# Index queries between the key units, and band and index attention jobs in turn, in a streaming encoder step on eight cores

## The chip, the cores and the metric

The kernel runs on the eight cores of one Trainium2 chip. Every core runs the same program on its own part of the sequence and the cores exchange nothing. The time is device microseconds of the slowest core. A comparison takes several runs of both kernels on one chip; a page of the profile shows one execution on its slowest core, here core 6. Five engines work side by side, each through its own list of instructions in program order: TensorE (PE; PEld are its weight loads), VectorE (DVE), ScalarE (ACT), GpSimd (POOL) and SyncE (SP), which issues most of the DMAs. They meet at semaphores.

## The reference: what is computed

Two layers of an encoder step. Layer 0 makes one input projection for two groups of heads: A, attention in which an indexer picks the keys, and B, attention over a band of chunks with a learned bias. Layer 1 is a sliding window. Each layer ends in an output projection and a SwiGLU feed-forward part. Cut to what matters here:

```python
aq, ak, av, iq, ik, iw, bq, bk, bv = split_cols(rmsnorm(x) @ w_in, EVEN_SIZES)   # all rotary / normed as needed
score[t, s] = sum_h iw[t, h] * relu(iq[t, h] . ik[s])        # 8 index heads, masked to admissible chunks
out_a = softmax(aq . ak[top 256 of score]) . av              # A: the best 256 keys of every query
out_b = softmax(bq . bk[own and 8 chunks back] + bias) . bv  # B
x = x + concat(out_a, out_b) @ w_out;  x = x + swiglu(rmsnorm(x))
```

All in fp32. The outputs are the frames of both request groups and the new rows of the caches.

## The kernel before

**Tiles.** A core owns one tile of 128 queries (`OWN`, slot 7) and recomputes the tile ahead of it (`HALO`, slot 6), whose results layer 1 needs. The index keys come from all eight slots of 128 tokens. fp32 products are made as three products of high and low parts: every weight chunk lands in `raw` (a ring of four), ScalarE copies the high part to `w_hi` (`split_hi`, L401), and GpSimd, for some chunks together with VectorE, subtracts it to `w_lo` (`split_lo`, `split_lo_rest`, L406). A chunk is `shared` when GpSimd takes five eighths and VectorE the rest. A new chunk can go into a place of the ring when the chunk four before it is used up (`chunk_used`).

**Projection of layer 0.** `UNITS[0]` is a list of units (weight group, slot), written out by hand, and all engines walk through it in this order. A unit is eight k-tiles of three matmuls (L671 to L673). The order is: index keys with the A keys and values (ikv, 328 columns, chunks 0 and 1) of slots 0 to 7, index queries (iq, 512 columns, chunks 2 and 3) of slots 7 and 6, band keys (bk, chunks 4 and 5) of slots 2 to 7, band values (bv, chunks 6 and 7), then bq and aq. Tokens come in four pairs of slots: `first_hi` (ScalarE) and `first_lo` (VectorE) make the parts of the activations, `first_squares` and `first_acc` the squares, and `token_sums` on TensorE sums them behind the first unit of each pair. For a unit ScalarE squares the heads (`squares`), VectorE sums them (`sums`), GpSimd makes the factors (`rstd`), VectorE norms and rotates (`finish`), TensorE transposes two units later (`turn`), ScalarE or VectorE stores the transposed tile.

**Index scores.** 32 products `PIECES` (a head, a tile, a half of the keys) are set between the k-tiles of units 12 and 13. ScalarE takes the relu, VectorE adds to `score` (`weigh`). Then the 256 best are found by a search for the bound, bit by bit: `SEARCH` lists VectorE's items (a bit is count, reached, bound; `finals_of` makes the mask), and ScalarE does half of the own tile's search (`OWN_SEARCH`, `own_items`). `ITEMS_AFTER` and `OWN_AFTER` say how many items follow which unit, `ITEMS_PER_STEP` and `OWN_PER_STEP` how many follow a step of the attention.

**Attention of layer 0.** `PLANS[0]` lists four jobs of four steps, two heads a step: band own, band halo, index halo, index own. In a step TensorE makes the logits (L746), VectorE adds the mask and takes the maximum (`mask_logits`, L1631), ScalarE exponentiates (L1066), TensorE transposes (L774), ScalarE copies (L1082), TensorE multiplies by the values (L791), two steps behind. Band heads add a tile that GpSimd makes of mask and bias (`biased`, L1259 and L1260; 16 heads, buffers `added`). Ahead of index halo the halo search has to be done, ahead of index own all of it. The logits lie in a ring `L`: four places of 640 columns for band heads, three of 1024 for index heads; a job of the other kind waits until the last heads of the job before it are transposed (`wait_logits_free`). The four chunks of output weights are tied to steps:

```python
        def out_chunk_at(layer, n):

            k = n - PLANS[0].first[2]
```

so chunk k of them is split at step 8 + k: on ScalarE behind the exponentials of the step, on GpSimd behind the bias of the step and the low half of the heads' output (`out_lo`).

Behind the attention come the output projection and the feed-forward part of layer 0 and all of layer 1; the change doesn't touch their code, but for one wait of the output projection.

Of the kernel before, what the change touches and what calls it, by code (L numbers as in the profile page):

```python
# [64 lines left out]
UNITS = [[(g, s) for g, x in enumerate(EVEN_GROUPS) for s in unit_slots(0, x[0])],  # L65
# [5 lines left out]
def first_unit(layer, g):  # L71
    return min(u for u, x in enumerate(UNITS[layer]) if x[0] == g)

# [13 lines left out]
for _l in range(2):  # L87
# [13 lines left out]
PIECES = [(t, h + (g ^ swap), 512 * g, min(512, P * (TILE_SLOT[t] + 1) - 512 * g)) for t in range(2) for swap in range(2)  # L101
          for h in range(0, 8, 2) for g in range(2)]
FIRST_PIECE_UNIT = 12


def pieces_in(u, k=None):
    n = 16 * (u - FIRST_PIECE_UNIT)
    if not 0 <= n < len(PIECES):
        return range(0)
    return range(n, n + 16) if k is None else range(n + 2 * k, n + 2 * k + 2)  # L110
# [19 lines left out]
SEARCH += bits_of(1, False, range(15, 8, -1)) + [("merge", 0, None)] + bits_of(1, False, range(8, -1, -1)) + finals_of(1)  # L130
# [3 lines left out]
ITEMS_AFTER = {12: 4, 13: 4, 14: 6, 15: 3, **{u: 10 for u in range(16, 22)}, 22: 3, 23: 3, 24: 3}  # L134
ITEMS_PER_STEP = 5
# [3 lines left out]
OWN_AFTER = {13: 1, 14: 1, 15: 1, **{u: 2 for u in range(16, 22)}, 22: 3}  # L139
OWN_PER_STEP = 1  # L140
# [47 lines left out]
PLANS = [Plan([Job("B", 0), Job("B", 1), Job("A", 1), Job("A", 0)], 1, 2), Plan([Job("C", 0), Job("C", 1)], 2, 3)]  # L188


def build(nc, a):
    ctx = ExitStack()
    with ctx:
# [58 lines left out]
        x_acc = z("x_acc", [P, KT // 2, 2 * P], 102)  # L252
# [3 lines left out]
        kT_b, iqT, ikT = z("kT_b", [P, 4, B_SLOTS, P], 64), z("iqT", [P, 2, 4, P], 76), z("ikT", [P, SLOTS * P], 80)  # L256
# [9 lines left out]
        added = [z(f"added{i}", [P, 640], kb) for i, kb in enumerate((102, 76, 58, 55, 104.5))]  # L266
# [4 lines left out]
        own_flags, own_signs = z("own_flags", [P, 1024], 112, mybir.dt.uint8), z("own_signs", [P, 512], 112, I32)  # L271
        halo_signs = z("halo_signs", [P, 512], 12, I32)
# [84 lines left out]

        def added_of(m):

            return added[m] if m < 5 else added[(3, 4, 0)[m % 3]]  # L360

        def wait_logits_free(eng, plan, n, h):

            job, s = plan.jobs[plan.steps[n][0]], asem[0]
            m, b_heads = 2 * n + h, 2 * plan.first[2]
# [43 lines left out]
        def shared(i):  # L409

            return i < 2 or 4 <= i < 8 or i >= UP[0]
# [494 lines left out]
        def _(act):  # L906
# [8 lines left out]
            def first_squares(c):  # L915
                if c:
                    act.wait_ge(tok_acc, c)
# [1015 lines left out]
```

## Time and profile before

| what | us |
|---|---|
| median of 3 runs | 799.86 (799.38 to 801.75) |
| profiled execution, its own time | 798.77 |
| span of its slowest core (6); of all cores | 797.0; 783.1 to 797.0 |
| TensorE busy in the span | 709.8 (89%) |
| VectorE, POOL, ACT busy | 508.7, 495.3, 412.6 |
| layer 0: projection | 16.3 to 195 |
| layer 0: attention | 196 to 307 |
| layer 0: output projection and feed-forward part | 307 to 523 |
| layer 1 | 523 to 797 |

The profiled execution's time exceeds the span by the launch and the end around it, 1.8 us, and lies 1.1 us below the median. The granted clock is given as a share of 2.4 GHz; 0.5 is the level of 1.2 GHz.

### The profile page before, as it was taken

How to read it: one execution, taken by the hardware profiler on the slowest of the kernel's cores; microseconds unless marked ns; L12 is line 12 of the kernel's file. 1: busy time of each engine (PE TensorE's matmuls, PEld its weight loads, DVE VectorE, ACT ScalarE, POOL GpSimd, SP SyncE). 2: the span in 40 equal slices, each digit the busy share in tenths (PEclk: the TensorE clock that was granted, in tenths of full speed). 3: DMA queues.
4: the chain of work that ended last, by engine and by line, in shares of the span. 5: the costliest groups of instructions: out<-in, count | busy, mean ns of one | idle time of the engine just before them, and what ended most of it. 6: DMA issues, size and time to landing. Idle time of an engine off the chain costs nothing.

```text
span 797.0 us, 12117 instructions; the slowest of 8 cores (783.1 to 797.0 us)
## 1 busy us (share of the span) xinstructions
PE 709.8 (89%) x4402; PEld 602.0 (76%) x4402; DVE 508.7 (64%) x1032; ACT 412.6 (52%) x688; POOL 495.3 (62%) x508
## 2 busy tenths in 40 slices
PE   1986999999889599899999999988665979999998
PEld 1984746887556368688888888877444979999998
DVE  3764487998877932856666645463754468778642
ACT  5722455774799564544453444451675345555442
POOL 3578512537854600778888788776334277889884
PEclk9998999999899799899999999998776778889999
DMA  8925800017002101645545445563112055656582
GB/s 227 293 118 154 285 1 1 27 57 267 1 19 90 53 2 29 213 176 185 207 163 178 146 146 184 200 211 112 38 70 105 5 190 213 226 213 215 186 253 69
DMA packets 21627, 110.09 MB, mean 138 GB/s; under 512 B 2880, under 2 KB 5184, under 8 KB 12480
## 3 DMA queue, kind: packets, MB, share of 16 engines
q1 hardware_dynamic: 19552, 107.68, 40.1%
q10 hardware_dynamic: 2016, 1.64, 0.6%
q8 instruction: 35, 0.57, 0.3%
q14 instruction: 24, 0.20, 0.1%
HBM read 107.02 MB, written 2.29 MB: 137 GB/s over the span
## 4 chain that ended last, share of the span: by engine, by line
PE 72%; ACT 8%; DVE 7%; issue 3%; POOL 2%; DVEq 0%; POOLq 0%; ACTq 0%
PE bank L822 14%; PE s_banks L822 13%; PE bank L823 6%; PE s_banks L823 6%; PE s_banks L671 4%; PE s_banks L673 4%; PE s_banks L672 4%; PE s_banks L746 3%; PE bank L791 3%; ACT w_hi L401 3%; PE bank L650 2%; PE bank L774 2%; PE s_banks L821 2%; ACT PT L1082 2%; PE bank L821 1%
## 5 line engine op out<-in xcount | busy, mean ns | idle before, releaser
L406 POOL TENSOR_TENSOR w_lo<-raw,w_hi 128x320 fp32r<-128x320 f32 (+5 forms) x328 | 364.2, 1138 | 162.4 <-ACT w_hi L401 161.8
L401 ACT ACTIVATE w_hi<-raw 128x2048 fp32r<-128x2048 f32 (+3 forms) x102 | 175.4, 1719 | 173.9 <-PE s_banks L821 77.0
L822 PE MATMUL s_banks<-xg_hl,w_hi 128*128 128x512 f32 (+1 forms) x420 | 139.8, 389 | 9.3 <-DVE x L1666 9.3
L406 DVE TENSOR_TENSOR w_lo<-raw,w_hi 128x768 fp32r<-128x768 f32 (+5 forms) x92 | 107.4, 1168 | 57.5 <-ACT w_hi L401 57.5
L823 PE MATMUL s_banks<-xg_hl,w_lo 128*128 128x256 f32 (+1 forms) x420 | 112.3, 267 | 0.0
L822 PE MATMUL bank<-h_hl,w_hi 128*128 128x512 f32 (+1 forms) x336 | 103.7, 372 | 0.0
L822 PEld LDWEIGHTS s_banks<-xg_hl,w_hi 128*128 128x128 f32 x420 | 85.0, 202 | 18.3 <-issue 9.8
L671 PE MATMUL s_banks<-w_hi,act_hi 128*128 128x512 f32 (+1 forms) x192 | 75.3, 392 | 21.7 <-POOL w_lo L406 21.5
L823 PE MATMUL bank<-h_hl,w_lo 128*128 128x256 f32 (+1 forms) x336 | 87.0, 259 | 0.0
L823 PEld LDWEIGHTS s_banks<-xg_hl,w_lo 128*128 128x128 f32 x420 | 85.6, 204 | 1.3
L672 PE MATMUL s_banks<-w_hi,act_lo 128*128 128x512 f32 (+1 forms) x192 | 71.8, 374 | 0.0
L673 PE MATMUL s_banks<-w_lo,act_hi 128*128 128x512 f32 (+1 forms) x192 | 71.8, 374 | 0.0
L822 PEld LDWEIGHTS bank<-h_hl,w_hi 128*128 128x128 f32 x336 | 63.2, 188 | 7.5
L671 PEld LDWEIGHTS s_banks<-w_hi,act_hi 128*128 128x128 f32 x192 | 37.8, 197 | 37.1 <-issue 27.3
L823 PEld LDWEIGHTS bank<-h_hl,w_lo 128*128 128x128 f32 x336 | 63.9, 190 | 0.4
L822 PE MATMUL bank<-xg_hl,w_hi 128*128 128x512 f32 (+1 forms) x196 | 63.7, 382 | 0.0
L823 PE MATMUL bank<-xg_hl,w_lo 128*128 128x256 f32 (+1 forms) x196 | 51.6, 263 | 0.0
L1210 POOL TENSOR_SCALAR head_rstd<-head_ss,tok_eps 128x8 f32<-128x8 f32 (+2 forms) x24 | 8.1, 337 | 64.6 <-DVE head_ss L1402 63.9
L1365 DVE TENSOR_SCALAR_CACHE_REDUCE flags<-score,ranking 128x896 bf16<-128x896 int16 (+2 forms) x40 | 46.9, 1172 | 1.3
L1082 ACT ACTIVATE PT<-bank 128x512 f32<-128x512 f32 (+1 forms) x72 | 33.7, 541 | 17.0 <-PE bank L774 16.8
L822 PEld LDWEIGHTS bank<-xg_hl,w_hi 128*128 128x128 f32 x196 | 38.6, 197 | 3.9
L673 PEld LDWEIGHTS s_banks<-w_lo,act_hi 128*128 128x128 f32 x192 | 37.4, 195 | 5.4
(207 smaller groups left out, 1477.5 us busy)
## 6 DMA issues: line engine op xcount, KB each, us to landing
raw<-in_w SPq DMA_DIRECT2D x66, 1024.0 KB, 5.8
raw<-in_w SPq DMA_DIRECT2D x32, 704.0 KB, 4.4
x_stage<-in_x_slots SPq DMA_DIRECT2D x8, 512.0 KB, 7.1
raw<-in_w SPq DMA_DIRECT2D x2, 656.0 KB, 11.0
consts<-in_consts SPq DMA_DIRECT2D x1, 1033.5 KB, 14.2
bias<-in_bias SPq DMA_DIRECT2D x1, 1028.0 KB, 7.6
score<-in_a_mask SPq DMA_DIRECT2D x1, 1024.0 KB, 6.2
kT_b<-in_cache_b_kT SPq DMA_DIRECT2D x1, 1024.0 KB, 10.9
```

The source lines that it names most:

```text
L401: act.activation(w_hi[i % RING][:, 0:w], raw[i % RING][:, 0:w], ACT.Copy).then_inc(hi_made, 1)
L406: return eng.tensor_tensor(w_lo[i % RING][:, c0:c1], raw[i % RING][:, c0:c1], w_hi[i % RING][:, c0:c1].bitcast(F32), ALU.subtract)
L671: pe.matmul(out, x_hi(k), hi, start=(k == 0), stop=False)
L672: pe.matmul(out, x_lo(k), hi, start=False, stop=False)
L673: mm = pe.matmul(out, x_hi(k), lo, start=False, stop=(k == KT - 1))
L746: mm = pe.matmul(dst[:, c:c + w], query(job, pair, r), keys(job, pair, r, c // P, w), start=True, stop=True)
L791: mm = pe.matmul(bank(6)[64 * half:64 * half + 64, P * place_:P * place_ + q], values(job, pair, half, b), PT[:, c:c + q], start=(b == 0), ...
L821: return pe.matmul(out[:, 0:2 * n], hi, x_hl[:, :, 0:n], start=False, stop=True)
L822: pe.matmul(out[:, 0:2 * n], hi, x_hl[:, :, 0:n], start=first, stop=False)
L823: return pe.matmul(out[:, 0:n], lo, x_hl[:, 0, 0:n], start=False, stop=False)
L1082: act.activation(dst, src, ACT.Copy).then_inc(s.pt_out, 1)
L1365: ins = dve.tensor_scalar(flags, src, b_, None, ALU.is_ge, ALU.add, accum_out=at_least[:, ts])
```

## The change

Units. `KEYS_FIRST` puts index keys of slots 6 and 7 first, then index queries of 7 and 6, then index keys of slots 0 to 5; the rest follows as before. The pairs of slots are loaded in the order 3, 0, 1, 2 (`PAIR_ORDER`). The query weights (chunks 2 and 3) are now loaded behind the constants and ahead of the third pair, become shared, and are split at units 0 and 1; chunks 4 and 5 are split around the last key unit (unit 9), chunks 6 and 7 two units later. The squares are summed in place.

Scores. The pieces are ordered by key half: the first half of the keys, for both tiles, lies in unit 10, the second half in unit 12. The numbers of search items behind each unit and step change.

Attention. The jobs come in the order band own, index halo, band halo, index own. Band heads keep their numbers (`band_head`), and two more `added` buffers are used.

```diff
+PAIR_ORDER = [3, 0, 1, 2]
+KEYS_FIRST = [(0, HALO), (0, OWN), (1, OWN), (1, HALO)] + [(0, s) for s in range(HALO)]
+UNITS = [KEYS_FIRST + [(g, s) for g, x in enumerate(EVEN_GROUPS) if g > 1 for s in unit_slots(0, x[0])],
...
+PIECES = [(t, h + ((t + swap) % 2), 0, 512) for h in range(0, 8, 2) for swap in range(2) for t in range(2)]
+PIECES += [(t, h, 512, P * (TILE_SLOT[t] + 1) - 512) for t in range(2) for h in range(8)]
+PIECE_UNITS = (last_unit(0, 0) + 1, last_unit(0, 0) + 3)
...
-ITEMS_AFTER = {12: 4, 13: 4, 14: 6, 15: 3, **{u: 10 for u in range(16, 22)}, 22: 3, 23: 3, 24: 3}
-ITEMS_PER_STEP = 5
+ITEMS_AFTER = {12: 8, 13: 5, 14: 5, 15: 5, **{u: 10 for u in range(16, 22)}, 22: 3, 23: 3, 24: 3}
+STEP_ITEMS = [7, 4, 4, 0]
...
-OWN_AFTER = {13: 1, 14: 1, 15: 1, **{u: 2 for u in range(16, 22)}, 22: 3}
-OWN_PER_STEP = 1
+OWN_AFTER = {13: 2, 14: 1, 15: 1, **{u: 3 - u % 2 for u in range(16, 22)}, 22: 2}
+OWN_PER_STEP = 2
...
-PLANS = [Plan([Job("B", 0), Job("B", 1), Job("A", 1), Job("A", 0)], 1, 2), Plan([Job("C", 0), Job("C", 1)], 2, 3)]
+PLANS = [Plan([Job("B", 0), Job("A", 1), Job("B", 1), Job("A", 0)], 1, 2), Plan([Job("C", 0), Job("C", 1)], 2, 3)]
...
+        ADDED = (0, 1, 2, 3, 4, 0, 3, 4, 5, 6, 5, 6, 3, 5, 6, 3)
...
         def shared(i):
-            return i < 2 or 4 <= i < 8 or i >= UP[0]
+            return i < 8 or i >= UP[0]
...
         def split_in_projection(split, eng, layer, u, before):
             g = UNITS[layer][u][0]
+            last = u == last_unit(layer, g) and (layer or g != 1)
+            if layer == 0 and u == last_unit(0, 0) + 2:
+                g, last = 1, True
...
@@ SyncE @@
             for dst, src in CONSTS:
                 sp.dma_start(dst, src).then_inc(const_in, 16)
+            load_chunk(sp, 2)
+            load_chunk(sp, 3)
             load_x(2)
...
@@ ScalarE, ahead of the projection @@
             first_squares(0)
             first_hi(1)
-            first_squares(1)
-            first_hi(2)
+            split_hi(act, 2)
+            split_hi(act, 3)
...
@@ GpSimd, project @@
                     rstd(layer, u)
-                    if layer == 0 and 4 <= u < 8:
-                        i, half = divmod(u, 2)
-                        w = CHUNKS[i] // 2
-                        ins = lo_part(pool, i, w * half, w * half + w)
-                        if half:
-                            ins.then_inc(lo_made, 1)
+                    if layer == 0 and u < 2:
+                        split_lo(pool, 2 + u)
...
@@ GpSimd, add_bias @@
                         elif m >= 5:
-                            pool.wait_ge(s.logit, m - 4 if m == 5 else m - 2)
+                            last_use = max([x for x in range(m) if ADDED[x] == ADDED[m]], default=7)
+                            if m == 9:
+                                pool.wait_ge(topk_step, HALO_ITEMS)
+                            pool.wait_ge(s.logit, last_use + 1 + (8 if last_use >= 8 else 0))
+                        if ADDED[m] == 3 and m >= 8:
+                            pool.wait_ge(s.pv_mm, plan.first[2])
...
@@ VectorE, first_acc @@
-                dve.tensor_tensor(x_acc[:], x_sq[:, 0:KT // 2, :], x_sq[:, KT // 2:KT, :], ALU.add).then_inc(tok_acc, 1)
+                half = x_sq[:, 0:KT // 2, :]
+                dve.tensor_tensor(half, half, x_sq[:, KT // 2:KT, :], ALU.add).then_inc(tok_acc, 1)
...
@@ VectorE, attention @@
-                        for j, done in ((2, HALO_ITEMS), (3, len(SEARCH))):
+                        for j, done in ((1, HALO_ITEMS), (3, len(SEARCH))):
```

## Rows read from the trace of the kernel before

**Rows 1.** Busy time by stretch: us, engines (instructions), granted clock, DMA share, GB/s

```profile
16.30:34.00 17.70, 17.43 (x110) 16.89 (x110) 12.40 (x30) 15.04 (x29) 11.29 (x15) 1.00 0.97 279
...
28.10:82.60 54.50, 45.59 (x281) 39.77 (x281) 34.02 (x98) 20.85 (x36) 40.43 (x50) 0.94 0.57 186
...
82.60:195.00 112.40, 112.36 (x486) 79.60 (x487) 91.66 (x183) 66.72 (x121) 47.08 (x48) 1.00 0.30 104
```

**Rows 2.** Timeline of TensorE, front: start, us, instruction [idle before, releaser]

```profile
16.34 0.61 PE L671 MATMUL s_banks<-w_hi,act_hi 128*128 128x328 f32 x1 [16.34 <-POOL w_lo L406]
...
28.09 0.31 PE L671 MATMUL s_banks<-w_hi,act_hi 128*128 128x328 f32 x1
...
70.52 0.80 PE L671 MATMUL s_banks<-w_hi,act_hi 128*128 128x512 f32 x1 [5.17 <-POOL w_lo L406]
...
75.94 0.55 PE L637 MATMUL s_banks<-consts,p_out 128*64 128x128 f32 x4
...
76.50 0.47 PE L671 MATMUL s_banks<-w_hi,act_hi 128*128 128x512 f32 x1
...
82.61 0.48 PE L671 MATMUL s_banks<-w_hi,act_hi 128*128 128x512 f32 x1
```

**Rows 3.** Waits of the first 335 us: total us, times, longest

```profile
PE s_banks L637 <- DVE kT_a L1486: 3.7, 2, 2.3
```

**Rows 4.** Timeline of VectorE, attention of layer 0

```profile
197.70 0.82 DVE L1631 CUSTOM_DVE_ANT_0 L<-s_banks,added 128x640 f32<-128x640 f32 x1 [0.94 <-PE s_banks L746]
...
202.41 1.15 DVE L1365 TENSOR_SCALAR_CACHE_REDUCE flags<-score,ranking 128x896 bf16<-128x896 f32 x1
...
204.10 1.15 DVE L1365 TENSOR_SCALAR_CACHE_REDUCE flags<-score,ranking 128x896 bf16<-128x896 f32 x1
...
227.91 2.02 DVE L1388 TENSOR_TENSOR_SCAN mask_cum<-flags 128x896 f32<-128x896 bf16 x1
...
236.62 0.83 DVE L1631 CUSTOM_DVE_ANT_0 L<-s_banks,added 128x640 f32<-128x640 f32 x1 [0.88 <-POOL added L1260]
...
242.47 1.09 DVE L1631 CUSTOM_DVE_ANT_0 L<-s_banks,score 128x896 f32<-128x896 f32 x1 [5.01 <-PE bank L774]
...
259.46 1.08 DVE L1631 CUSTOM_DVE_ANT_0 L<-s_banks,score 128x896 f32<-128x896 f32 x1
...
275.96 1.23 DVE L1631 CUSTOM_DVE_ANT_0 L<-s_banks,score 128x1024 f32<-128x1024 f32 x1
```

**Rows 5.** DMA issues of the first 110 us: count, size, median us to landing

```profile
consts<-in_consts SPq DMA_DIRECT2D x1, 1033.5 KB, 14.2
```

**Rows 6.** Timeline of the DMA queue of SyncE

```profile
5.47 0.98 SPq L572 DMA_DIRECT2D consts<-in_consts  x1
```

**Rows 7.** Timelines of GpSimd and ScalarE, attention of layer 0

```profile
234.52 1.24 POOL L1259 TENSOR_SCALAR added<-band_mask,bias 128x384 f32<-128x384 f32 x1
...
235.72 0.73 POOL L1260 TENSOR_TENSOR added<-band_mask,bias 128x256 f32<-128x256 f32 x1
...
247.71 4.99 POOL L406 TENSOR_TENSOR w_lo<-raw,w_hi 128x512 fp32r<-128x512 f32 x4 [11.25 <-ACT w_hi L401]
...
239.53 0.83 ACT L1066 ACTIVATE L<-L,neg_max 128x640 f32<-128x640 f32 x1
...
245.73 1.90 ACT L401 ACTIVATE w_hi<-raw 128x2048 fp32r<-128x2048 f32 x1
```

**Rows 8.** Timelines of ScalarE, GpSimd and VectorE, front

```profile
28.08 0.35 ACT L944 ACTIVATE v_a<-s_banks,tok_rstd 128x128 f32<-128x128 f32 x1
...
29.64 0.85 POOL L1213 TENSOR_TENSOR head_rstd<-head_rstd,neg_half 128x3 f32<-128x3 f32 x1
...
71.51 6.65 POOL L406 TENSOR_TENSOR w_lo<-raw,w_hi 128x320 fp32r<-128x320 f32 x8
...
31.98 3.98 DVE L1319 SCALAR_TENSOR_TENSOR act_lo<-x_stage,norm_gain,act_hi 128x256 fp32r<-128x256 f32 x8
```

**Rows 9.** Timeline of GpSimd, output projection of layer 0

```profile
325.12 4.51 POOL L406 TENSOR_TENSOR w_lo<-raw,w_hi 128x320 fp32r<-128x320 f32 x4 [1.60 <-ACT w_hi L401]
```

More of the change, by code:

```diff
@@ L356, in logits_of, with band_head @@
             return L[:, c:c + job.width]
+        def band_head(plan, n, h):
+            return 2 * (plan.steps[n][1] + plan.jobs[0].steps * plan.jobs[plan.steps[n][0]].t) + h
+        ADDED = (0, 1, 2, 3, 4, 0, 3, 4, 5, 6, 5, 6, 3, 5, 6, 3)
         def added_of(m):
-            return added[m] if m < 5 else added[(3, 4, 0)[m % 3]]
+            return added[ADDED[m]]
         def wait_logits_free(eng, plan, n, h):
-            job, s = plan.jobs[plan.steps[n][0]], asem[0]
-            m, b_heads = 2 * n + h, 2 * plan.first[2]
-            before = m - 4 if job.kind == "B" else max(m - 3, b_heads - 1)
+            j = plan.steps[n][0]
+            m, s = 2 * n + h, asem[0]
+            before = max(m - (4 if plan.jobs[j].kind == "B" else 3), 2 * plan.first[j] - 1)
             if before >= 0:
@@ L382, in chunk_used @@
                 if half == 0:
-                    eng.wait_ge(half_used, l * len(GROUPS[0]) + g + 1)
+                    before = sum(1 for n in range(len(GROUPS[l])) if last_unit(l, n) < last_unit(l, g))
+                    eng.wait_ge(half_used, l * len(GROUPS[0]) + before + 1)
                 else:
@@ L437, in split_in_projection @@
             g = UNITS[layer][u][0]
+            last = u == last_unit(layer, g) and (layer or g != 1)
+            if layer == 0 and u == last_unit(0, 0) + 2:
+                g, last = 1, True
             i = PROJ[layer] + 2 * g + RING + (0 if before else 1)
-            if u == last_unit(layer, g) and i < OUT[layer]:
+            if last and i < OUT[layer]:
                 split(eng, i)
@@ L732, in logits @@
                         pe.wait_ge(ccache_in, 48)
-                    if n == (4 if layer else plan.first[2]):
+                    if n == (4 if layer else plan.first[1]):
                         pe.wait_ge(tr_out, count_units(turned, layer, len(UNITS[layer]) - 1))
@@ L1561, in project @@
                     if opens_pair:
-                        token_factors(u // 2, u)
-                    if layer == 0:
+                        token_factors(pair, s)
+                    if layer == 0 and u in PIECE_UNITS:
+                        split_lo_rest(dve, RING + u - last_unit(0, 0))
                         for i in pieces_in(u):
@@ L1650, in attention @@
                     if layer == 0 and n < plan.first[3]:
-                        topk_items(min(ITEMS_PER_STEP, HALO_ITEMS - items[0]) if n < plan.first[2] else ITEMS_PER_STEP)
+                        topk_items(min(STEP_ITEMS[plan.steps[n][0]], (HALO_ITEMS if n < plan.first[1] else len(SEARCH)) - items[0]))
                     if layer and out_chunk_at(layer, n) is not None:
```

102 lines of the change are left out of this document (48 added, 54 removed).

## Prediction

> **What bounds the kernel now.** I read the stages first, then layer 0 engine by engine, since the change touches nothing behind layer 0's attention. From the first key unit to the first band-key unit TensorE is busy 45.59 of 54.50 us, and from there to the end of the projections 112.36 of 112.40 us [rows 1]. So a delay ahead of 82.6 us goes through undiminished, and nothing between 82.6 and 195 us can take it up.
>
> In the front stretch the timeline of TensorE [rows 2] shows where the time goes. It works from 16.34 to 82.61 us, 66.3 us. Two turns wait for a key column, 3.7 us together [rows 3]; the first index-query unit waits 5.17 us for GpSimd's w_lo and then runs half a unit in 5.42 us (70.52 to 75.94), where the unit behind it takes 6.1 us whole (76.50 to 82.61): the 1.2 GHz level behind a wait, 2.4 us lost. Waits are 11.3 us, work 55.0 us.
>
> In the attention I follow VectorE's masked logits, one pair for each step [rows 4]: step 0 at 197.70, step 8 (the first index step) at 242.47, step 11 at 259.46, step 12 at 275.96 us. Eight band steps take 44.8 us, 5.6 each; index steps 5.67 each; then VectorE finishes the own tile's search before it may mask step 12, 16.5 us after step 11. From step 0 to step 12 it is 78.3 us.
>
> **The change, part one: the front.** The units become index keys of slots 6 and 7, index queries 7 and 6, and then six key units; the band keys follow at once. The matmuls stay the same: 55.0 us. What has to be worked out is who is late.
>
> *The query weights (chunks 2 and 3).* They are now loaded behind the constants, which land at 5.47 + 14.2 = 19.7 us [rows 5, 6]. 2.1 MB at 279 GB/s, the rate of that stretch [rows 1], take 7.5 us: chunk 3 lands at 27.2. ScalarE splits both ahead of everything else in the projection, 1.9 us each [rows 7], so it comes to unit 0's squares at 29.1. From those squares over the head sums to the end of GpSimd's head factors took 28.08 to 30.49, 2.4 us [rows 8], plus 0.2 for the index weights of slot 6: 31.7. Only behind the factors stands the low half of chunk 2 in GpSimd's queue. It is now shared, five eighths for GpSimd; eight such pieces, two chunks, took 6.65 us [rows 8], so one takes 3.4 and ends at 35.1. TensorE is through with unit 1 at 28.1 (the row of 28.09 is the first matmul of the unit behind it): it waits 7.0 us, and runs the next half unit at the 1.2 GHz level, 2.4 lost. Chunk 3 follows behind two tables and another pair of factors, 2.4 us, and its own 3.4 to 4.5 us: 40.9 to 42.0, where TensorE wants it at 40.5. I take 1.0.
>
> *Token sums.* VectorE now sums the squares in place, one pair at a time, behind the splits of the same unit. In the second key pair, VectorE still has to finish a query unit, make the factors and write eight act_lo, 3.98 us [rows 8], before it adds the squares. I reckon 3.5 us of waiting at the sums of pair 2 and the turn ahead of it; the bounds are 0 (if ScalarE's copies come early) and 5.
>
> *Chunk 4, the band keys' first half.* Before, two query units (12 us) lay between the last key unit and the first band-key unit and hid its split. Now nothing lies between, as its buffer is held by the key weights until the middle of the last key unit. Counted from the end of that unit: the high half is ready 0.1 us later, squares, sums and factors 2.1 more (2.4 less the value copy), the low half 3.4: 5.6. TensorE has 0.4 us of turn to do: 5.2 us of wait, and again 2.4 of low clock. Chunk 5 is hidden: the score pieces now lie inside that unit, 1.96 us for each eighth of it by the starts of two sets, so its second half comes 8 us later.
>
> Waits then: 7.0 + 2.4 + 1.0 + 3.5 + 5.2 + 2.4 = 21.5 against 11.3, **+10.2 us**. The bounds are +5 (no wait at the sums, chunk 3 no hindrance, the load 1 us early) and +14 (all upper ends, the load at a lower rate).
>
> Pieces, search and projection. The 32 pieces cost TensorE what they cost before; they begin in the first band-key unit instead of the third, the search starts at about the same time as before, and TensorE gets to its end 10 us later, so the six more items that VectorE is given until then (3.4 us) are covered by that; without this cover they would be late at step 0. ScalarE's eight counts of the own search move forward with it. I cost them at nothing.
>
> **Part two: the attention in the order band own, index halo, band halo, index own.** The halo search must be done at step 4 instead of 8. An item triple is 1.69 us (202.41 to 204.10) [rows 4]. Step 0 with the unit finish behind it: 197.70 to 202.41, 4.7, and seven items 3.9: 8.6. Step 1: two masks 1.6, items 3.9: 5.6. Step 2: masks 1.6, then the finals, of which the scan is 2.0 and three are priced as a count (1.2): 7.7. Step 3: masks 1.6. Sum 23.5. Then the layout of the logits changes, and the first mask of the next job waits for the transposes of the last one: 5.0 us in the trace (236.62 + 0.83 to 242.47). Until the first mask of step 4: 28.5 us.
>
> Index halo: three steps of 5.67 and a pair of 1.09: 19.2. TensorE and not ScalarE's weight splits, which leave this job, is what I take for its pace. Change of layout again: 5.0.
>
> Band halo, steps 8 to 11, is where I expect the loss. The output weights' splits are tied to step numbers 8 to 11 (out_chunk_at), which were index steps and are now band steps. GpSimd has in its queue, in this order: bias for step 8, low half of output chunk 0, bias for step 9, low half of chunk 1, and so on. The low half waits for the high half, which ScalarE makes at the end of the step behind its exponentials; before, GpSimd idled 11.25 us ahead of the first of them for that reason [rows 7]. So a ring closes: second mask of step n, exponential 1.0, high half 1.9, low half 4.99, bias of the first head 1.24 + 0.73, of the second as much, second mask 0.8: 12.5, with hand-offs 12.7 us. Step 8's bias is made ahead; three steps go round the ring, and one of them has a head copy of 0.6 in it: 38.7. With step 8's masks, 1.6, and a short change of layout (exponential 1.0, transposes 1.3), 2.5, step 12 is reached. The own search's last 31 items fit in the 32 places of steps 4 to 11, so step 12 no longer waits for it.
>
> Sum: 28.5 + 19.2 + 5.0 + 1.6 + 38.7 + 2.5 = 95.5 against 78.3: **+17.2 us**, the 16.5 us before step 12 included. The lower bound of the ring is GpSimd's own work, 4.99 + 3.8 = 8.8 a step (+5); the upper one is a slower split (below). The last job and all behind it stay.
>
> **Sum.** +10.2 + 17.2 = +27.4. The profiled execution took 798.77 us, so 826.2; the median of before lies 1.1 above it: **827 us**.
>
> **Rivals.**
> *GpSimd is overlapped.* If the high half came ahead of the exponentials, the ring would open to 8.8 us a step: 38.7 becomes 26.4, the time 815. For it: ScalarE idles in those steps. Against it: its order is fixed, exponentials first. 0.14.
>
> *The front hides the splits.* If the query weights and chunk 4 are in time (loads faster, factors earlier), 18.0 of the 21.5 us go, the front gains 7.8, and the attention's loss remains: +9.4, 809. Against it speak the places in the queues. 0.08.
>
> *Faster: GpSimd is never late.* One mechanism lies behind three waits, at chunk 2 and 3, at chunk 4 and in the ring: GpSimd's low halves behind something else in its queue. If they were ready in time everywhere, the front would lose 18.0 us of waits, and the ring would fall to band steps of 5.6, 16.8 for 38.7. That is 39.9 us: 12.5 below before, 787. It decides from the point where 27.4 of the 39.9 us, 69%, go. For it: GpSimd idles for long stretches; against it: it idles because it waits for the high half [rows 7], which the change makes no earlier in the band steps. 0.10.
>
> *Slower splits.* Four pieces of 320 took 4.51 us beside VectorE's work in the output projection [rows 9], against 3.33, half of the eight, in the quiet [rows 8]. With that factor 1.36 everywhere, the ring gets 5.4 and the front 3.5 us more: 836. 0.08. The Trainium skill (GPSIMD Engine Reference, Specifications) puts such a loss down to VectorE instructions with two SBUF inputs or in a two-port mode, which share GpSimd's interfaces. By that rule only the split of chunk 3, beside act_lo with its two SBUF inputs, would be hit, since the search's counts have one input: 1.1 us, 828. The trace agrees so far that 4.99 for four of 512 were taken beside those counts.
>
> That the change doesn't take away the search's wait at step 12 would need fewer places than items; I leave it out.
>
> **Chances.** The forecast has 0.60, its own range 818 to 834 (the front's bounds and two or three us in the steps). Range: 808 to 840, from the hidden front to the slow splits with some more; the 0.10 of the faster case and little else lies outside. Faster by over 0.3% (what a measurement here can tell from no change): 0.09; within it 0.02, when the faster rival gets only near its point; slower 0.89.
>
> **What the profile after would show.** First query unit starting near 35 us behind w_lo; first band-key unit near 92 us behind w_lo, against 82.6; projections' end near 205; masks of steps 9 to 11 about 12.7 us apart, waiting for the added tile, with GpSimd waiting for ScalarE's w_hi between them; no long search run before step 12. I am wrong if the band-halo steps run at 5 to 6 us, or if the band keys start before 85 us.

## The result, and the profile after

| | before | after |
|---|---|---|
| median of the runs, us | 801.27 (10 runs) | 845.38 (9 runs) |
| ratio, with its 95% interval | 1 | 1.0528 (1.0482 to 1.0573) |
| profiled execution, and span of its slowest core | 798.77, 797.0 | 845.46, 843.7 |
| TensorE busy; mean granted clock of that core | 709.8; 0.927 | 737.5; 0.898 |
| VectorE, POOL, ACT busy | 508.7, 495.3, 412.6 | 518.0, 496.8, 415.0 |
| median over all executions of the fastest core's span | 785.6 | 827.7 |

Slower by 5.3%, where 827 was forecast and 840 was the upper end: direction right, size missed by 18 us. In most executions the cores of a chip differ by 11 us or more of span, as pairs of neighbouring cores, not always the same ones, are granted less clock (0.81 in long stretches of the profiled executions) behind layer 0's attention, where the change does nothing, so each experiment below gives, beside its ratio of the slowest cores, the median of the fastest core's span (the last line of the table), which this seldom reaches.

The same milestones as in the prediction, in both profiled executions (core 6 before, core 3 after; start of the instruction):

| us | before | forecast | after |
|---|---|---|---|
| first index-query unit | 70.52 | 35.1 | 36.51 |
| first band-key unit | 82.61 | 92 | 97.09 |
| first mask of step 0 (projection done) | 197.70 | 208 | 218.26 |
| from there to the first mask of step 4 | – | 28.5 | 29.68 |
| step 4 to step 8 | – | 24.2 | 24.56 |
| step 8 to step 12 | – | 42.8 | 48.52 |
| step 0 to step 12 | 78.26 | 95.5 | 102.76 |
| step 12 to the last mask | 21.81 | 21.8 | 23.28 |

The last mask is 46.5 us later than before (297.77, now 344.30), the span 46.7 us longer: all of the loss lies in the front and in the attention, none behind (from the last mask to the end 499.2 us before and 499.4 after on these two cores).

The front, TensorE's timeline after (start, us, instruction, idle time before it and who ended it), against [rows 2]:

```profile
36.51 0.80 PE L688 MATMUL s_banks<-w_hi,act_hi 128*128 128x512 f32 x1 [9.18 <-POOL w_lo L420]
...
43.39 0.50 PE L688 MATMUL s_banks<-w_hi,act_hi 128*128 128x512 f32 x1 [1.79 <-POOL w_lo L420]
...
71.28 3.20 PE L639 MATMUL bank<-ones,x_sq 128*128 128x1 f32 x16 [2.32 <-DVE x_sq L1343]
...
97.09 0.76 PE L688 MATMUL s_banks<-w_hi,act_hi 128*128 128x512 f32 x1 [5.78 <-POOL w_lo L420]
...
124.78 1.13 PE L667 MATMUL bank<-ikT,iqT 64*128 64x512 f32 x4 [2.19 <-DVE kT_a L1501]
```

The waits foretold for chunk 2, chunk 3, the token sums and chunk 4 are all there, and a fifth one behind them: the second set of score pieces waits 2.19 us for the last key column (and 0.56 us go at 64.72, for a query column). The token sums take 3.20 us, where those of other pairs take 1.84. The windows show why (columns as in [rows 1]):

```profile
36.50:54.50 18.00, 16.20 (x58) 11.83 (x59) 9.70 (x19) 3.76 (x10) 9.40 (x14) 0.78 0.50 157
71.30:80.90 9.60, 9.60 (x50) 8.88 (x51) 2.20 (x10) 0.78 (x4) 3.88 (x7) 0.64 0.00 0
97.10:110.00 12.90, 12.90 (x38) 5.36 (x38) 6.39 (x10) 5.01 (x10) 3.89 (x4) 0.79 1.01 329
126.00:142.00 16.00, 16.00 (x59) 7.39 (x60) 14.54 (x17) 8.27 (x17) 8.35 (x7) 0.89 0.48 132
```

Behind each of these waits the granted clock, mean of the stretch, is 0.78, 0.64, 0.79 and 0.89: part of it at the level of 1.2 GHz. Counting half of the time at that level as lost, (1 - clock) x length gives an estimate of the loss: 4.0, 3.5, 2.7 and 1.8 us (the first a little less, as the wait at chunk 3 lies inside that window).

The attention, VectorE's masks after, against [rows 4] (steps 0, 4, 8, 9, 10, 11, 12):

```profile
218.26 0.82 DVE L1649 CUSTOM_DVE_ANT_0 L<-s_banks,added 128x640 f32<-128x640 f32 x1 [0.41 <-PE s_banks L763]
...
247.94 1.09 DVE L1649 CUSTOM_DVE_ANT_0 L<-s_banks,score 128x896 f32<-128x896 f32 x1 [5.52 <-PE bank L791]
...
272.50 0.83 DVE L1649 CUSTOM_DVE_ANT_0 L<-s_banks,added 128x640 f32<-128x640 f32 x1 [3.04 <-PE bank L791]
...
284.06 0.82 DVE L1649 CUSTOM_DVE_ANT_0 L<-s_banks,added 128x640 f32<-128x640 f32 x1 [6.33 <-POOL added L1276]
...
297.09 0.82 DVE L1649 CUSTOM_DVE_ANT_0 L<-s_banks,added 128x640 f32<-128x640 f32 x1 [7.74 <-POOL added L1276]
...
309.60 0.82 DVE L1649 CUSTOM_DVE_ANT_0 L<-s_banks,added 128x640 f32<-128x640 f32 x1 [7.36 <-POOL added L1276]
...
321.02 1.22 DVE L1649 CUSTOM_DVE_ANT_0 L<-s_banks,score 128x1024 f32<-128x1024 f32 x1 [3.47 <-PE bank L791]
```

Steps 9 to 11 wait 6.3 to 7.7 us each for the added tile. One turn of the ring, from the second mask of step 10 to that of step 11, on three engines:

```profile
298.92 0.82 DVE L1649 CUSTOM_DVE_ANT_0 L<-s_banks,added 128x640 f32<-128x640 f32 x1 [0.99 <-POOL added L1276]
...
299.79 0.83 ACT L1081 ACTIVATE L<-L,neg_max 128x640 f32<-128x640 f32 x1 [0.90 <-DVE neg_max L1649]
...
300.61 1.89 ACT L415 ACTIVATE w_hi<-raw 128x2048 fp32r<-128x2048 f32 x1
...
302.58 4.94 POOL L420 TENSOR_TENSOR w_lo<-raw,w_hi 128x512 fp32r<-128x512 f32 x4 [2.61 <-ACT w_hi L415]
...
307.51 1.23 POOL L1275 TENSOR_SCALAR added<-band_mask,bias 128x384 f32<-128x384 f32 x1
...
310.63 0.72 POOL L1276 TENSOR_TENSOR added<-band_mask,bias 128x256 f32<-128x256 f32 x1
...
311.52 0.82 DVE L1649 CUSTOM_DVE_ANT_0 L<-s_banks,added 128x640 f32<-128x640 f32 x1 [1.08 <-POOL added L1276]
```

Mask, exponential, high half, low half, two biases, mask: 12.6 us, the links in the order and of the size that the prediction gave. The second masks of steps 9, 10 and 11 lie at 285.97, 298.92 and 311.52.

Behind step 11 comes what was not foreseen: TensorE, which waits in every turn of the ring, is at the lower level for most of it (0.59 in the last turn), and makes the change of jobs there.

```profile
297.10:309.60 12.50, 8.98 (x38) 5.99 (x38) 4.04 (x9) 5.11 (x8) 9.89 (x10) 0.59 0.50 138
309.60:321.00 11.40, 10.35 (x38) 6.04 (x38) 6.79 (x7) 4.79 (x8) 7.56 (x6) 0.55 0.40 126
...
310.49 5.69 PE L763 MATMUL s_banks<-kT_a,qT_a 64*128 64x512 f32 x8 [3.54 <-DVE neg_max L1649]
```

The logits of step 12 take 5.69 us; behind them stand the values of step 10 (2.40) and then the transposes for which step 12 waits. From the second mask of step 11 it is 9.50 us to step 12.

### The profile page after: what moved, and what is told of

The parts are those of the page before. It is cut to its first block, busy times and chain, and to the rows that moved or that the text cites. A ratio compares the mean times of both kernels' runs of the same rounds, so it can differ in the third digit from the quotient of the medians.

```text
span 843.7 us, 12133 instructions; the slowest of 8 cores (838.1 to 843.7 us)
## 1 busy us (share of the span) xinstructions
PE 737.5 (87%) x4402; PEld 618.7 (73%) x4402; DVE 518.0 (61%) x1034; ACT 415.0 (49%) x688; POOL 496.8 (59%) x512
## 3 DMA queue, kind: packets, MB, share of 16 engines
HBM read 107.02 MB, written 2.29 MB: 130 GB/s over the span
## 4 chain that ended last, share of the span: by engine, by line
PE 63%; DVE 12%; POOL 6%; ACT 6%; issue 4%; DVEq 0%; ACTq 0%; POOLq 0%
PE bank L839 13%; PE s_banks L839 12%; PE bank L840 6%; PE s_banks L840 6%; PE s_banks L763 4%; PE bank L808 3%; DVE flags L1380 3%; POOL w_lo L420 3%; ACT w_hi L415 3%; PE bank L791 2%; PE s_banks L688 2%; PE bank L667 2%; PE s_banks L690 2%; PE s_banks L689 2%; PE s_banks L838 2%
## 5 line engine op out<-in xcount | busy, mean ns | idle before, releaser
L420 DVE TENSOR_TENSOR w_lo<-raw,w_hi 128x768 fp32r<-128x768 f32 (+5 forms) x94 | 112.6, 1198 | 53.1 <-ACT w_hi L415 53.1
L688 PE MATMUL s_banks<-w_hi,act_hi 128*128 128x512 f32 (+1 forms) x192 | 77.5, 403 | 32.5 <-POOL w_lo L420 32.4
L689 PE MATMUL s_banks<-w_hi,act_lo 128*128 128x512 f32 (+1 forms) x192 | 73.5, 383 | 0.0
L690 PE MATMUL s_banks<-w_lo,act_hi 128*128 128x512 f32 (+1 forms) x192 | 73.5, 383 | 0.0
L1288 POOL TENSOR_TENSOR o_hl<-y,o_hl 128x512 fp32r<-128x512 f32 (+1 forms) x8 | 9.4, 1180 | 63.4 <-ACT o_hl L1108 63.4
L689 PEld LDWEIGHTS s_banks<-w_hi,act_lo 128*128 128x128 f32 x192 | 38.8, 202 | 4.3
```

Source lines behind the costliest of these rows:

```text
L420: return eng.tensor_tensor(w_lo[i % RING][:, c0:c1], raw[i % RING][:, c0:c1], w_hi[i % RING][:, c0:c1].bitcast(F32), ALU.subtract)
L688: pe.matmul(out, x_hi(k), hi, start=(k == 0), stop=False)
L689: pe.matmul(out, x_lo(k), hi, start=False, stop=False)
L690: mm = pe.matmul(out, x_hi(k), lo, start=False, stop=(k == KT - 1))
```

## The experiments

Theory: the attention's loss is the ring through GpSimd's queue, the front's is low halves that stand late in that queue, and both carry a price in granted clock behind each wait. Rivals: the steps are slow for the low clock itself; the work of the splits costs the same wherever it lies; the one part only loses because of the other. "Fastest core" is the median named above (785.6 before, 827.7 after).

**Undoing the ring, `ring_open`.**

```diff
-            k = n - PLANS[0].first[2]
+            k = n - PLANS[0].first[1]
```

> The changed kernel with one edit: the four output-weight chunks are split at the index-halo steps (4 to 7) instead of the band-halo steps (8 to 11). Theory (ring through GpSimd's queue): the masks of steps 8 to 11 come 5 to 6 us apart instead of 12.9, without a wait for the added tile; from the first mask of step 8 to that of step 12 it is about 25 us instead of 48.5, so some 23 us less than the changed kernel: 822. Rival 1 (the steps are slow because TensorE has fallen to the 1.2 GHz level or because of the bias itself): the steps stay at 9 us or more, 832 or more. Rival 2 (the splits cost the same wherever they lie): the index-halo steps grow by what the band-halo steps lose, 842 to 846.

Ratio 1.045 (1.0374 to 1.0526); fastest core 807.4, 20.3 less than the changed kernel. VectorE's masks of steps 8, 9 and 12, and GpSimd around step 8:

```profile
273.92 0.82 DVE L1649 CUSTOM_DVE_ANT_0 L<-s_banks,added 128x640 f32<-128x640 f32 x1 [9.24 <-POOL added L1276]
...
280.72 0.82 DVE L1649 CUSTOM_DVE_ANT_0 L<-s_banks,added 128x640 f32<-128x640 f32 x1
...
298.02 1.23 DVE L1649 CUSTOM_DVE_ANT_0 L<-s_banks,score 128x1024 f32<-128x1024 f32 x1 [0.38 <-PE bank L791]
...
262.01 9.91 POOL L420 TENSOR_TENSOR w_lo<-raw,w_hi 128x512 fp32r<-128x512 f32 x8
...
271.90 1.25 POOL L1275 TENSOR_SCALAR added<-band_mask,bias 128x384 f32<-128x384 f32 x1
```

From step 8 to step 12 it is 24.1 us (25 expected) instead of 48.5; steps 9 to 11 follow after 6.8, 4.5 and 5.2 us, and the index-halo steps are no slower (243.17 to 258.83 for steps 4 to 7). So the ring is shown and the first rival falls. The second holds for a part: step 8 now waits 9.24 us, its bias behind the last two splits, and steps 4 to 8 take 30.75 us instead of 24.56. By the ratio the run comes to 836 us, well above the theory's 822: the slowest cores of the profiled execution spent 516.9 us behind the last mask, 499.4 in the changed kernel, in stages that the edit doesn't touch.

**The same splits in the same steps, but the bias ahead of them, `bias_first`.**

```diff
...
+                    if bias_at(n) and not ahead(n):
                         biased(plan)(n)
                     for g in plan.outs.get(n - 1, []):
                         out_lo(g)
+                    if bias_at(n + 1) and ahead(n + 1):
+                        biased(plan)(n + 1)
...
```

`ahead` holds for steps 9 to 11.

> The changed kernel with one edit: in the band-halo steps GpSimd makes the bias of the next step ahead of the low half of this step's output chunk. The splits stay in steps 8 to 11. Theory (the order in the queue closes the ring): step 9 comes about 4 to 5 us behind step 8, steps 10 and 11 go at GpSimd's own work, 8.8 us each; 38.5 becomes about 22, so 828. Rival (the split's work itself, not its place, sets the pace, each split to be paid before step 12): 12 us a step as before or step 12 late by the same, 840 to 846.

Fastest core 815.0, 12.7 less than the changed kernel; the profiled execution took 824.86. VectorE's masks of steps 8, 11 and 12 with the scan between them, and GpSimd:

```profile
267.78 0.82 DVE L1653 CUSTOM_DVE_ANT_0 L<-s_banks,added 128x640 f32<-128x640 f32 x1 [3.04 <-PE bank L791]
...
290.00 0.82 DVE L1653 CUSTOM_DVE_ANT_0 L<-s_banks,added 128x640 f32<-128x640 f32 x1 [1.97 <-POOL added L1276]
...
292.67 11.03 DVE L1407 TENSOR_TENSOR_SCAN mask_cum<-late_flags 128x1024 f32<-128x1024 bf16 x1
...
305.84 1.23 DVE L1653 CUSTOM_DVE_ANT_0 L<-s_banks,score 128x1024 f32<-128x1024 f32 x1
...
291.71 9.84 POOL L420 TENSOR_TENSOR w_lo<-raw,w_hi 128x512 fp32r<-128x512 f32 x8
```

From step 8 to step 11 it is 22.2 us, as the theory has it (about 22), against 37.1 in the changed kernel: the order in the queue made the difference. Then step 12 comes 15.8 us behind step 11, since the last scan of the own search takes 11.03 us beside GpSimd's two chunks; in the changed kernel, and on every core of ten other runs, the same scan took 2.29, with GpSimd idle. So the rival, that the splits are paid before step 12, holds for a part.

**The attention alone, `attention_only`, and the front alone, `front_only`.** The first is the kernel before with the change's parts from the plan onwards, the second the changed kernel with these undone.

```diff
-PLANS = [Plan([Job("B", 0), Job("B", 1), Job("A", 1), Job("A", 0)], 1, 2), ...
+PLANS = [Plan([Job("B", 0), Job("A", 1), Job("B", 1), Job("A", 0)], 1, 2), ...
```

> The kernel before with the new order of the attention's jobs and all that belongs to it, and the old order of units and old front. Theory (front and attention lose apart and add up): from the first mask of step 0 to the last of step 15 about 26 us more than before, as in the changed kernel's trace: 801 + 26 = 827. Rival (the attention loses more because the projection came late): 810 to 815 here. My prediction's own term was +17.2: 818.

> The changed kernel with the old order of the attention's jobs (band own, band halo, index halo, index own): the new front alone. Theory: the projection ends 20 us later than before (waits for low halves at chunks 2, 3 and 4, the 1.2 GHz level behind each, late token sums) and nothing gives it back: 801 + 20 = 821. Rival (the delay is taken up, since the search for the own tile's keys makes the old order wait 16.5 us at step 12): 805 to 810. My prediction's own term was +10.2: 811.

`attention_only`: ratio 1.0251 (1.0191 to 1.0311), fastest core 807.5, 21.9 above before. `front_only`: 1.0211 (1.0190 to 1.0232), fastest core 801.2, 15.6 above. The two add up to 37.5 of 42.1: both parts lose by themselves, the attention 4.7 more than my term, the front 5.4 more. By the ratios they come to 821 and 817 us, 6 and 4 less than the theory's 827 and 821. Masks of steps 0 and 12 in the first (101.6 us from step 0 to step 12, with an on-time front; 101.6 to 103.5 on the eight cores), and in the second TensorE's waits at chunks 2 and 4 and the first mask:

```profile
195.95 0.82 DVE L1642 CUSTOM_DVE_ANT_0 L<-s_banks,added 128x640 f32<-128x640 f32 x1 [0.94 <-PE s_banks L752]
...
297.56 1.23 DVE L1642 CUSTOM_DVE_ANT_0 L<-s_banks,score 128x1024 f32<-128x1024 f32 x1 [2.28 <-PE bank L780]
```

```profile
35.25 0.80 PE L682 MATMUL s_banks<-w_hi,act_hi 128*128 128x512 f32 x1 [7.14 <-POOL w_lo L413]
...
94.30 0.76 PE L682 MATMUL s_banks<-w_hi,act_hi 128*128 128x512 f32 x1 [5.79 <-POOL w_lo L413]
...
214.54 0.82 DVE L1638 CUSTOM_DVE_ANT_0 L<-s_banks,added 128x640 f32<-128x640 f32 x1 [0.42 <-PE s_banks L757]
```

The wait at chunk 2 is 7.14 us here, the 7.0 that I gave; over the cores of this execution and that of the changed kernel it goes from 5.4 to 9.3 us, so the 9.18 of core 3 is near the upper end.

**The low clock by itself, `ring_busy`.** Copies of one logits product fill TensorE's idle time in the ring.

```diff
+                                again = 10 if layer == 0 and plan.first[2] < n < plan.first[3] and half and c == 0 else 1
+                                for _ in range(again):
                                     mm = pe.matmul(dst[:, c:c + w], query(job, pair, r), keys(job, pair, r, c // P, w),
```

> The changed kernel with nine more copies of one logits product in steps 9, 10 and 11, so that TensorE has some 7.7 us more work in each step of the ring, in which it is idle now. Theory (the change of jobs behind step 11 takes 9.5 us because TensorE, having idled, runs at the 1.2 GHz level): the granted clock stays at 2.4 GHz through the ring, the steps stay at 12.7 us (GpSimd sets them), and the first mask of step 12 comes 4.5 to 5.5 us behind the last of step 11 instead of 9.5: 5 us less in all, though TensorE does 23 us of work more. Rival (the clock falls for another reason, or the added work is on the path): the steps grow to 15 us or more, 10 to 30 us more in all.

Fastest core 822.9 in three executions, 4.8 less than the changed kernel, with more work for TensorE. The windows that answer to the two of the changed kernel above, on core 3:

```profile
293.50:306.00 12.50, 11.15 (x41) 5.46 (x42) 4.05 (x9) 4.45 (x8) 9.88 (x10) 1.00 0.01 2
306.00:314.00 8.00, 7.32 (x60) 4.85 (x54) 6.79 (x7) 6.07 (x11) 3.77 (x4) 1.00 0.93 353
```

The clock is 1.00 instead of 0.59 and 0.55, and step 12 comes 8.0 us behind the first mask of step 11 instead of 11.4; seven of the eight cores have it so. The ring's steps don't get shorter: 11.6, 14.3 and 12.5 us (11.6, 13.0 and 12.5 in the changed kernel); in the second of them the copies keep TensorE busy throughout. So the low clock is a price of its own, 4.1 us from step 8 to the last mask on these two cores, and the ring's pace isn't made by it.

The Trainium skill (TensorE: Matmul & The Clock Gate, Part 1) says that the array's clock follows how busy TensorE has been. Seven cores agree: 0.59 in a turn with TensorE busy for 8.98 of 12.50 us, 1.00 in the same turn with 11.15. On core 0 the clock fell all the same, to 0.78 with 11.37 of 12.70 us busy (293.0 to 305.7), the copies ran at that level, and step 12 came 16.4 us behind step 11; why it fell there is open.

**The query units behind two key pairs, `queries_later`; with the squares moved as well, `later_and_squares`.**

```diff
-KEYS_FIRST = [(0, HALO), (0, OWN), (1, OWN), (1, HALO)] + [(0, s) for s in range(HALO)]
+KEYS_FIRST = [(0, HALO), (0, OWN), (0, 0), (0, 1), (1, OWN), (1, HALO)] + [(0, s) for s in range(2, HALO)]
...
@@ later_and_squares only @@
+            first_squares(1)
             split_hi(act, 2)
             split_hi(act, 3)
...
-                    if layer == 0 and u in (0, 5, 7):
+                    if layer == 0 and u in (5, 7):
                         first_squares(1 + u // 3)
...
-                    if layer == 0 and u in (1, 5, 7):
+                    if layer == 0 and u in (0, 5, 7):
                         first_acc(1 + u // 3)
```

> The changed kernel with one edit in its list of units: the two index-query units come behind two key pairs (6, 7, 0, 1) instead of one. Theory (the query weights' low halves are late by their place): the waits at chunks 2 and 3 (9.2 and 1.8 us) and the 1.2 GHz level behind them (4.0 us) go, the first band-key unit starts 12 to 15 us earlier, at 82 to 85 us instead of 97.1, and the time falls to 831 to 833. Rival (the wait moves on: the activations of the second or third pair or the token sums become late in its place): less than 6 us gained, 840 or more.

> The changed kernel with the query units behind two key pairs, and the squares of the second pair ahead of the splits of the query weights on ScalarE (their sum one unit earlier on VectorE). Without the second edit TensorE waited 4.5 us at the token sums of the second pair for the summed squares, and 3 us of low clock followed; 837 and, in the front, the band keys at 87.5 us. Theory (the same place in the queue made that wait): it goes, the band keys start at 80 to 82 us, the time falls by 6 to 831. Rival (the split of the query weights is now late again, since it starts 2 us later): the band keys start at 86 us or more, 836 or more.

`queries_later`: ratio 1.0398 (1.0299 to 1.0498), fastest core 821.1, 6.6 less than the changed kernel, half of what the theory wanted. TensorE's waits in it, and then in `later_and_squares`:

```profile
36.51 3.57 PE L639 MATMUL bank<-ones,x_sq 128*128 128x1 f32 x16 [4.53 <-DVE x_sq L1343]
...
87.50 0.77 PE L688 MATMUL s_banks<-w_hi,act_hi 128*128 128x512 f32 x1 [5.63 <-POOL w_lo L420]
```

```profile
48.94 0.69 PE L654 MATMUL s_banks<-consts,p_out 128*64 128x128 f32 x4 [6.54 <-ACT kT_a L991]
...
91.56 0.77 PE L688 MATMUL s_banks<-w_hi,act_hi 128*128 128x512 f32 x1 [5.62 <-POOL w_lo L420]
```

The waits at chunks 2 and 3 are gone, and 4.53 us at the next pair's token sums have come for them (3.3 to 8.8 on the eight cores): ScalarE makes the squares behind the splits of the query weights, until 30.76 us, and VectorE adds them from 34.58 us on, behind a unit's finish and its own part of a low half. Moving squares and sum ahead took that wait to 1.37 us and brought one of 6.54 us for a key column: ScalarE's copy waits for the token factors, which stand on GpSimd behind the low half of chunk 3. Ratio 1.0500 (1.0396 to 1.0604), fastest core 822.9: nothing gained, the theory missed. The rival's number came (band keys at 86 us or more), but not its cause: no unit waited for the query weights.

**Less of the low halves on GpSimd, `share_to_vector`.**

```diff
+            if 2 <= i < 6:
+                return CHUNKS[i] // 4
             return CHUNKS[i] * 5 // 8 if shared(i) else CHUNKS[i]
```

> The changed kernel with GpSimd's part of the low halves of chunks 2 to 5 cut from five eighths to a quarter, VectorE taking the rest. Theory (GpSimd's low half, the last link, sets the waits at chunk 2, 3 and 4): 1.6 to 1.9 us instead of 4.0 for GpSimd, VectorE 2 to 3 us for its 1536 columns, beside it: the waits at chunk 2 and chunk 4 fall from 7.2 to 9.2 and 5.8 to about 5 to 7 and 3.5, the wait at chunk 3 to 0; 4 to 6 us less, 840. Rival (VectorE's two-input subtraction holds GpSimd up by as much as it takes off it, as GpSimd's tables took 1.58 us instead of 0.60 beside VectorE's sum of squares): within 2 us of the changed kernel.

Ratio 1.0461 (1.0331 to 1.0591), fastest core 822.2, 5.5 less than the changed kernel. TensorE's waits at chunks 2 and 4, then GpSimd and VectorE at chunk 2:

```profile
34.07 0.79 PE L690 MATMUL s_banks<-w_hi,act_hi 128*128 128x512 f32 x1 [5.64 <-POOL w_lo L420]
...
90.37 0.76 PE L690 MATMUL s_banks<-w_hi,act_hi 128*128 128x512 f32 x1 [4.95 <-POOL w_lo L420]
...
29.80 1.62 POOL L1227 TENSOR_SCALAR head_rstd<-head_ss,tok_eps 128x3 f32<-128x3 f32 x1 [4.10 <-DVE head_ss L1419]
...
29.53 1.75 DVE L420 TENSOR_TENSOR w_lo<-raw,w_hi 128x1536 fp32r<-128x1536 f32 x1
```

The size is the theory's by the fastest core, and the wait at chunk 2 is within what was expected (5 to 7 us), on this core; the others fall less, to 4.95 us at chunk 4 (3.5 expected) and 1.43 at chunk 3 (0 expected). At chunk 2 a part is lost again: the head factor, 0.27 us elsewhere on GpSimd, takes 1.62 beside VectorE's subtraction.

**Putting parts together.** `attention_open` is `attention_only` with the splits at steps 4 to 7, `bias_of_8_early` that with the bias of step 8 made at step 4; `open_and_later` joins `ring_open` and `queries_later`, `all_together` all edits but the copies.

```diff
+                    early = plan.first[2] if layer == 0 else -1
+                    if 0 < n < n_steps and plan.jobs[plan.steps[n][0]].kind == "B" and n != early:
                         biased(plan)(n)
+                    if layer == 0 and n == plan.first[1]:
+                        biased(plan)(early)
...
```

> The kernel before with the new order of the attention's jobs and the output-weight chunks split in the index-halo steps (4 to 7): old front, new order, no ring. Theory (the ring is nearly all of the attention's loss): the new order alone measured 822, and moving the splits took 19 to 20 us from cores of one clock level in the changed kernel: 802 to 803, no measurable change against before. Rival 1 (the new order is worth something of itself, since the own search's 16.5 us ahead of step 12 are now covered by band steps): 785 to 792. Rival 2 (more changes of layout of the logits cost by themselves, 5 us each): 808 to 812.

> The kernel before with the new order of jobs, the splits in the index-halo steps, and GpSimd's bias for step 8 made at step 4, ahead of the splits. Without the last edit, step 8 came 15.1 us behind step 7 with a wait for the added tile, as the bias stood behind the last split. Theory (what is left of the attention's loss is that wait): step 8 comes 8 to 9 us behind step 7, some 6 us less, and from the first mask of step 0 to that of step 12 it is 78 us, as in the kernel before: the time is 797 to 800, no change or just faster. Rival 1 (something else ends the wait, such as the change of layout): 803 as without the edit. Rival 2 (the covered search gives the full 16.5 us back): 788 or less.

> The changed kernel with both edits: splits of the output weights in the index-halo steps, and query units behind two key pairs. Theory (the two losses add up): 845 - 19 - 13 = 813. Rival (one delay hides behind the other, for instance the search becomes the bound when the projection ends earlier): 820 or more. Below 800 would be the better version of this change.

> The changed kernel with all edits: splits at steps 4 to 7, bias of step 8 at step 4, query units behind two key pairs, squares of the second pair ahead of the query weights, VectorE taking three quarters of chunks 2 to 5. Theory (the losses add up and come from the places in the queues): 804.6, measured for the first and third edit, less 6 for the bias, less 6 for the sums, less 2 for the share at chunk 4: 790 to 793, faster than the kernel before by 1%. Rival (the search becomes the bound in the band-own steps when the projection ends earlier, or the waits move on): 798 or more.

| | ratio to before | fastest core | against before (785.6) |
|---|---|---|---|
| `attention_open` | runs of 803.35 and 804.44 us | 789.6 | +4.0 |
| `bias_of_8_early` | 0.9926 (0.9887 to 0.9966) | 781.4 | -4.2 |
| `open_and_later` | 1.0065 (1.0006 to 1.0124) | 798.3 | +12.7 |
| `all_together` | 1.0059 (1.0031 to 1.0088) | 791.5 | +5.9 |

`attention_open` came within 2 us of the theory's 802 to 803, `open_and_later` by its ratio to 806, 7 us below the 813 that the theory gave; by the fastest core its two edits nearly add up (20.3 + 6.6 = 26.9 us, together 29.4). `bias_of_8_early` is faster than both kernels, by 0.3 to 1.1% against the one before. Its masks of steps 0, 8 and 12 on core 4, and then the last job on core 4 of the kernel before and here (columns as in [rows 1]):

```profile
195.45 0.82 DVE L1645 CUSTOM_DVE_ANT_0 L<-s_banks,added 128x640 f32<-128x640 f32 x1 [0.94 <-PE s_banks L752]
...
251.32 0.82 DVE L1645 CUSTOM_DVE_ANT_0 L<-s_banks,added 128x640 f32<-128x640 f32 x1 [3.42 <-PE bank L780]
...
273.88 1.23 DVE L1645 CUSTOM_DVE_ANT_0 L<-s_banks,score 128x1024 f32<-128x1024 f32 x1 [0.38 <-PE bank L780]
```

```profile
273.64:295.34 21.70, 20.41 (x163) 14.34 (x164) 9.68 (x17) 12.65 (x24) 1.27 (x1) 0.89 0.01 2
273.88:293.97 20.09, 18.80 (x155) 13.16 (x156) 9.69 (x18) 13.23 (x26) 1.28 (x1) 1.00 0.09 25
```

Step 8 comes 9.3 us behind step 7, 15.1 in `attention_open`, and from step 0 to step 12 it takes 78.4 us (75.6 to 79.6 on the eight cores), as the theory had it (78) and as in the kernel before (78.3). Step 12 no longer waits for the own search, for which it came 16.5 us behind step 11 before [rows 4], but steps 0 to 7 have become longer by as much: 55.9 us instead of 44.8. The gain lies behind step 12: the last job, with the clock granted in full, takes 20.1 us instead of 21.7 (on six of the eight cores), and from the last mask to the end it is 487.8 us instead of 490.4. `all_together` missed its forecast of 790 to 793 by 13 us or so (by its ratio, 805): the front still waits 4.8 to 5.0 us at chunk 4 and 2.9 to 4.2 for a key column, and step 0 comes at 206.4 to 209.5.

## Why the prediction missed

**Right, and shown.** Both parts lose by themselves, for the reasons given: query weights late on GpSimd, chunk 4 late behind the last key unit, and the ring in the band-halo steps. The ring's three steps took 38.2 us (38.7 forecast), the band-own job 29.7 (28.5), the index-halo job with the change of layout 24.6 (24.2). The rivals fall: GpSimd was not overlapped (815), the front hid nothing (809), and it was late at all three places (787). That the splits make the ring was shown by taking them out of these steps, that it closes through the bias behind the low half by turning these two round; that the high half stands behind the exponentials is read from the trace alone.

**The front, +10.2 forecast, 20.6 measured.** The step that failed is the price of the waits in granted clock: I gave two stretches of low clock, 2.4 us each, behind chunk 2 and chunk 4. On core 3 there were five, about 12.0 us by the four windows above against 3.3 before (0.94 over 54.5 us, [rows 1]): 8.7 more, where I had 2.4 more. I counted "another 2.4" only where I had worked out a long wait; the clock also fell behind the short ones, at chunk 3, at the token sums (2.32 us of wait, 3.5 us lost) and at the key column. Core 3 is the dearest: from 36.5 to 218 us the eight cores lose some 7 to 13 us (0.93 to 0.96 granted), before (28.1 to 195 us) 2 to 5 (0.97 to 0.99), and the first mask is 19.1 us later in their median. A short wait doesn't bring it each time: before, one of 2.31 us (at 50.23) was followed by 1.00 until 56.0, and after, the one at the key column cost clock on five of the eight cores. No run took the low clock away from the front alone; its price there is worked out from these windows.

The waits themselves are 9.18 + 1.79 + 0.56 + 2.32 + 5.78 + 2.19 = 21.8 against 8.9 before, 12.9 more; mine were 16.7, 7.8 more. Of the 5.1 that are missing, 2.2 are chunk 2 on that core and 2.2 the key column, which I had not followed: VectorE stores it two units later, behind the head sums of that unit and its own part of a low half. 12.9 + 8.7, less 0.7 for an earlier start, make 20.9, against 20.6 measured. The upper bound of +14 was built of late ends and load rates alone, without the clock.

**The attention, +17.2 forecast, 24.5 measured up to step 12.** The term "a short change of layout, 2.5" was too small: it took the transposes at full speed, and left out that the next job's logits and the values of step 10 stand ahead of them on TensorE, at 1.2 GHz: 9.5 us from the last band mask to step 12. `ring_busy` gave 3.4 of it back by the clock alone, and in `ring_open`, at a granted clock of 1.00, the same change of jobs took 5.53 us; so some 3 of the missing 7 us are the work left out, and 4 the clock. The last job took 1.5 us more behind that, where the granted clock was 0.85 (0.88 before).

**Slower splits** was the rival that came nearest by its number (836), but that is luck: in the ring the splits took 4.94 us, the 4.99 of my sum, and not 1.36 times as much. I weighed the rule of the Trainium skill (GPSIMD Engine Reference, Specifications), that VectorE's instructions with two SBUF inputs contend with GpSimd for the interfaces that the two share, and let it hit chunk 3 beside act_lo alone. There the split took 3.52 us against 3.33 in the quiet; only its second half lay beside act_lo, and it was VectorE that paid, 1.16 and 1.07 us for two pieces of act_lo that take 0.48 alone. It hit chunk 2, beside VectorE's own part of the split and the sum of squares, both with two SBUF inputs: 4.03. The trace agrees with the rule at both places.

**Open.** Front and attention alone add up to 37.5 of the 42.1 us; where the other 4.6 arise was not settled. Some of it may lie behind the attention, in stages that the change doesn't touch: from the last mask to the end, the fastest three cores of `front_only` took 487.7 us, five of the eight before 490.4 to 490.5. How far the front could be mended was not settled: every edit moved its wait to another link of the same queues. No run took the wait at chunk 4 away, whose buffer is held by the key weights, nor moved the high half ahead of the exponentials in the ring.

## What to carry to other kernels

A piece of work tied to a step number moves with the order of the steps: look at who stands behind it in its engine's queue at the new place, and whether that one is waited for by the work that starts it. Moving the splits by four steps and one bias ahead of them turned +22 us into -4. And price a wait on TensorE with the slower work that may follow it, here even behind waits of two microseconds, and once more where the next stage opens with a long piece of its work.

## What the runs showed of the hardware

GpSimd and VectorE held each other up more than I had expected, by instructions that have nothing to do with each other. In the changed kernel, GpSimd's tables (128 x 192) beside and behind VectorE's sum of squares:

```profile
36.42 1.58 POOL L1208 TENSOR_TENSOR cos_g<-consts 128x192 f32<-128x192 f32 x1
37.96 0.60 POOL L1208 TENSOR_TENSOR sin_g<-consts 128x192 f32<-128x192 f32 x1
...
35.66 1.87 DVE L1343 TENSOR_TENSOR x_sq<-x_sq 128x1024 f32<-128x1024 f32 x1
```

1.58 us and 0.60 us for the same kind of instruction, the second one when VectorE had finished. The other way round, VectorE's scan took 11.03 us beside 9.84 us of GpSimd's subtractions in `bias_first`, on all eight cores, and 2.29 on all cores of eleven runs without them.
